# First head of a hybrid retention block: scale folded into the weights, and the first eight row tiles used before the shift is known

### What does this kernel compute?

```python
m = jax.nn.silu(cond) @ w_mod + b_mod            # split into sh, sc, gt
hx = rms_norm(x, norm_g) * (1.0 + sc_x) + sh_x   # (2048, 1024) for one batch element
hc = rms_norm(ctx, norm_g) * (1.0 + sc_c) + sh_c # (256, 1024)
q, k, v, z_a, u, v_g, z_b, g_a, g_b = split(hx @ w_in)
q, k = axial_rope(q / 16), axial_rope(k)         # 4 heads of 256
y_a = head_group_norm(retention_fwd(q, k, v) + retention_bwd(q, k, v)) * silu(z_a)
y_b = chunk_spatial_gating(u, v_g) * silu(z_b)
out = rms_norm(x + gt_x * ((sigmoid(g_a) * (y_a @ w_a) + sigmoid(g_b) * (y_b @ w_b)) @ w_out), final_g)
```

### What does the change do?

The twelve pieces of `w_mod` are cut anew: `wm0` to `wm3` hold the scale of all eight slices, `wm4` to `wm7` the shift. The first eight row tiles are transposed without scale or shift into `xnT`; the scale is multiplied into bf16 copies of the q, k and z weights of head 0 (`wkq`, `wz`) on VectorE, and the q, k products of blocks 0 and 1, the k product of block 2 and the z products of blocks 0 and 1 run on these. The part of the shift enters later: six columns of `W x shift` (`pe_bias`) are added inside the rotary products (`rope`) and in the SiLU. `hxT` of the blocks 0 to 2 is made once the shift is there. Raw q goes to SBUF first. The q products of blocks 2 and 3, and the z products of these blocks, take the place of the eight z groups in the backward pass of head 0, and the rotary products of q of the blocks 1 to 3 (six halves) move into it on VectorE. The loads are ordered anew: GpSimd's queue starts behind row tile 1 with k and q weights, `wm0` to `wm3`, z weights, then behind row tile 9 `wm4` to `wm7` and v weights; the row tiles 8 to 11 are issued when `wm3` has landed and the rest when `wm7` has. The masks (`dve_masks2`) move ahead of the last scale.

```diff
+    hx_dve = {0: (0, 2, 4, 6), 2: (0, 2, 4, 6), 3: (0, 1, 4, 5), 4: (0, 1, 2, 3)}
+    x_slot = list(range(8)) + [0, 1, 2, 3, 0, 1, 4, 8, 0, 1]
+    x_after = {8: 0, 9: 1, 10: 2, 11: 3, 12: 8, 13: 9, 14: 4, 15: 7, 16: 12, 17: 13}
...
     def pe_first(pe, kt):
 
-        src = hxd_done if kt in hx_dve[0] else hxa_done
-        pe.wait_ge(src.sem, src[0, kt])
-        if kt < 7:
-            pe_xtk(pe, kt + 1)
+        pe.wait_ge(ab_done.sem, ab_done["weights", kt // 2])
         for b, s in ((0, "k"), (0, "q"), (1, "k")):
             w = 1 if s == "k" else 0
-            if kt == 0 and b == 0:
-                pe.wait_ge(d_wh[w].sem, d_wh[w][0])
             for half in range(2):
-                last = pe.matmul(ps[pair_bank(0, b, s) + half][:], wh[:, w, kt, half * 128:(half + 1) * 128],
-                                 hxT[:, kt, b * 512:(b + 1) * 512], start=(kt == 0), stop=(kt == 7))
+                last = pe.matmul(ps[pair_bank(0, b, s) + half][:], wkq[:, w, kt, half * 128:(half + 1) * 128],
+                                 xnT[:, kt, b * 512:(b + 1) * 512], start=(kt == 0), stop=(kt == 7))
             if kt == 7:
                 last.then_inc(qk_mm.sem, 1)
...
+    def pe_q1(pe):
+
+        pe.wait_ge(raw_out.sem, raw_out["q0lo"])
+        group(pe, ps[2][:], [(wkq[:, 0, kt, 128:256], xnT[:, kt, 512:1024]) for kt in range(8)]).then_inc(qk_mm.sem, 1)
+
+    def pe_zraw(pe, t):
+
+        dt, tb = divmod(t, 2)
+        if t == 0:
+            pe.wait_ge(ab_done.sem, ab_done["wz"])
+        if t < 3:
+            pe.wait_ge(raw_out.sem, raw_out[("q0hi", "q1lo", "q1hi")[t]])
+        else:
+            pe.wait_ge(xn_done.sem, xn_done[9])
+        group(pe, ps[zraw_bank(t)][:], [(wz[:, kt, dt * 128:(dt + 1) * 128], xnT[:, kt, tb * 512:(tb + 1) * 512])
+                                        for kt in range(8)]).then_inc(z_mm.sem, 1)
+
+    def pe_k2(pe):
+
+        pe.wait_ge(xn_done.sem, xn_done[11])
+        for half in range(2):
+            last = group(pe, ps[2 + half][:], [(wkq[:, 1, kt, half * 128:(half + 1) * 128], hxT[:, kt, 1024:1536])
+                                               for kt in range(8)])
+        last.then_inc(qk_mm.sem, 1)
+
+    def pe_bias(pe):
+
+        pe.wait_ge(ab_done.sem, ab_done["shift", 7])
+        for i in range(6):
+            w, half = (1, 0, 3)[i // 2], i % 2
+            last = group(pe, ps[7][:, 32 + i:33 + i],
+                         [(wh[:, w, kt, half * 128:(half + 1) * 128], bcb[:, kt:kt + 1]) for kt in range(8)])
+        last.then_inc(mod_mm.sem, 1)
...
+    def pe_fill0(pe, n, i):
+
+        if i == 0:
+            if n == 0:
+                pe.wait_ge(rope_mul.sem, rope_mul[0, 3, "k", 1])
+            elif n in (2, 3):
+                pe.wait_ge(ctx_out.sem, ctx_out[0, n - 2])
+            elif n == 4:
+                pe.wait_ge(rope_mul.sem, rope_mul[0, 2, "q", 1])
+            elif n == 6:
+                pe.wait_ge(rope_mul.sem, rope_mul[0, 3, "q", 1])
+        if n < 4:
+            w, half, b = 0, n % 2, 2 + n // 2
+        else:
+            w, half, b = 3, n // 2 - 2, 2 + n % 2
+        for kt in range(4 * i, 4 * i + 4):
+            last = pe.matmul(ps[n % 4][:], wh[:, w, kt, half * 128:(half + 1) * 128], hxT[:, kt, b * 512:(b + 1) * 512],
+                             start=(kt == 0), stop=(kt == 7))
+        if i == 1 and n >= 4:
+            last.then_inc(z_mm.sem, 1)
+        elif i == 1 and half == 1:
...
 
     def pe_start(pe):
+        for t in range(8):
+            pe_xtk(pe, t)
         pe_mod(pe, 0)
-        pe_xtk(pe, 0)
-        for kt in range(8):
-            if kt < 7:
-                pe_mod(pe, kt + 1)
-            pe_first(pe, kt)
-        pe_pair0(pe, 1, "q")
+        pe_first(pe, 0)
+        for j in range(1, 4):
+            pe_mod(pe, j)
+            pe_first(pe, 2 * j - 1)
+            pe_first(pe, 2 * j)
+        pe_first(pe, 7)
+        pe_q1(pe)
+        for t in range(3):
+            pe_zraw(pe, t)
+        for t in range(8, 12):
+            pe_xtk(pe, t)
+        pe_mod(pe, 4)
+        pe_zraw(pe, 3)
+        pe_mod(pe, 5)
+        pe_k2(pe)
+        pe_mod(pe, 6)
+        pe_mod(pe, 7)
...
+    def dve_scale(dve, j):
 
         dve.wait_ge(mod_mm.sem, mod_mm[j])
-        if j < 8:
-            if j == 0:
...
-            dve.scalar_tensor_tensor(out=acol[:, :, j], in0=ps[7][:, 4 * j:4 * j + 2], scalar=b1col[:, j:j + 1],
-                                     in1=colv[:, 24 + j:25 + j].broadcast_to([128, 2]), op0=ALU.add, op1=ALU.mult)
-            dve.tensor_scalar(out=bcol[:, :, j], in0=ps[7][:, 4 * j + 2:4 * j + 4], scalar1=colv[:, j:j + 1], scalar2=None,
-                              op0=ALU.add).then_inc(ab_done.sem, 1)
-        else:
-            g = 2 * (j - 8)
-            dve.tensor_tensor(out=gcol[:, g:g + 2],
-                              in0=ps[4 + j % 2][:, 0:4].rearrange("p (a b) -> p a b", a=2)[:, :, 0],
-                              in1=colv[:, 16 + g:18 + g], op=ALU.add).then_inc(ab_done.sem, 1)
-
...
+    def dve_wz(dve):
+
+        dve.wait_ge(d_wh[3].sem, d_wh[3][0])
+        for kt in range(8):
+            last = dve.tensor_scalar(out=wz[:, kt, :], in0=wh[:, 3, kt, :], scalar1=acol[:, 0, kt:kt + 1],
+                                     scalar2=None, op0=ALU.mult)
...
+    def dve_rows(dve, kt):
+
+        dve.wait_ge(ab_done.sem, ab_done["shift", 4 + kt // 2])
+        dve.tensor_scalar(out=hxT[:, kt, 0:1024], in0=xnT[:, kt, :], scalar1=acol[:, 0, kt:kt + 1],
...
+    def dve_bias(dve):
+
+        dve.wait_ge(mod_mm.sem, mod_mm["bias"])
+        dve.tensor_copy(out=kqz[:], in_=ps[7][:, 32:38]).then_inc(ab_done.sem, 1)
...
-        dve.tensor_tensor(out=rt[:, 1, :], in0=ps[bank + 1][:], in1=(sn, cs)[f], op=ALU.mult).then_inc(rope_mul.sem, 1)
+        if (h, b, s) in unshifted:
+            at = 0 if s == "k" else 2
+            if s == "q":
+                lo, hi = raw[b][:, 0, :], raw[b][:, 1, :]
+            else:
+                lo, hi = ps[bank][:], ps[bank + 1][:]
+            if f == 0:
+                if s == "q":
+                    dve.wait_ge(raw_out.sem, raw_out[f"q{b}hi"])
+                dve.wait_ge(ab_done.sem, ab_done["bias"])
+            dve.scalar_tensor_tensor(out=rt[:, 0, :], in0=lo, scalar=kqz[:, at:at + 1], in1=(cs, sn)[f],
+                                     op0=ALU.add, op1=ALU.mult)
...
-        dve_ab(dve, 7)
+        for j in range(3):
+            dve_scale(dve, j)
+        dve_masks2(dve)
+        dve_scale(dve, 3)
+        dve_wz(dve)
+        dve_xb(dve, 8)
+        dve_xb(dve, 9)
+        dve_xn(dve, 8)
+        dve_xn(dve, 9)
+        dve_xb(dve, 10)
+        dve_xb(dve, 11)
+        dve_xn(dve, 10)
+        dve_xn(dve, 11)
+        dve_shift(dve, 4)
+        dve_rows(dve, 0)
+        dve_shift(dve, 5)
+        dve_rows(dve, 2)
+        dve_shift(dve, 6)
+        dve_shift(dve, 7)
+        dve_rows(dve, 4)
+        dve_rows(dve, 6)
+        dve_bias(dve)
         dve_rope(dve, 0, 0, "k")
         dve_rope(dve, 0, 1, "k")
-        for t in range(8, 12):
+        for kt in (0, 2, 4, 6):
+            dve_rows2(dve, kt)
+        dve_rope(dve, 0, 2, "k")
+        for t in range(12, 16):
             dve_xb(dve, t)
-        dve_rope(dve, 0, 0, "q")
-        dve_rope(dve, 0, 1, "q")
-        dve_hx(dve, 2, 1)
-        dve_xb(dve, 12)
-        dve_xb(dve, 13)
-        dve_rope(dve, 0, 2, "k")
-        dve_xb(dve, 14)
-        dve_xb(dve, 15)
-        dve_rope(dve, 0, 2, "q")
         dve_hx(dve, 3, 0)
         dve_hx(dve, 3, 1)
-        dve_masks2(dve)
+        dve_rope(dve, 0, 0, "q")
         dve_rope(dve, 0, 3, "k")
-        for t in range(16, 18):
-            dve_xb(dve, t)
-        dve_rope(dve, 0, 3, "q")
+        dve_xb(dve, 16)
+        dve_xb(dve, 17)
         dve_hx(dve, 4, 0)
-        dve_hx(dve, 4, 1)
 
...
             if c in (11, 7):
                 dve_kb(dve, h, (c - 7) // 4)
+            if h == 0 and c in (15, 14):
+                dve_rope_half(dve, 0, 2, "q", 15 - c)
+            if h == 0 and c in (10, 9):
+                dve_rope_half(dve, 0, 3, "q", 10 - c)
+            if h == 0 and c in (4, 3):
+                dve_rope_half(dve, 0, 1, "q", 4 - c)
...
-        for j in range(1, 8):
+        for j in range(4):
+            pool_wm(pool, j)
+        pool_wh(pool, 0, 3)
+        pool.wait_ge(d_xs[1].sem, d_xs[1][9])
+        for j in range(4, 8):
             pool_wm(pool, j)
         pool_wh(pool, 0, 2)
-        for s in "kq":
...
     def pool_back(pool, h):
-        if h < H - 1:
+        if h == 0:
+            pool.wait_ge(ctx_mm.sem, ctx_mm[0, 1])
+            pool_wh(pool, 1, 1)
+            pool_wh(pool, 1, 2)
+            pool_wm(pool, 11)
+            pool_rope(pool, 0, 2, "q")
+            pool.wait_ge(qk_mm.sem, qk_mm[0, 3, "q"])
+            pool_wh(pool, 1, 0)
+            pool_rope(pool, 0, 3, "q")
...
         for c in range(3):
             pool_qfb(pool, h, c)
+        if h == 0:
...
```

(83 more changed lines are left out.)

316 lines of the change are left out of this document (200 added, 116 removed).

### Where does the old version spend its time?

The page is one execution under the profiler, slowest core; times in us unless marked ns, Lnnn a source line. Parts: engine busy times, 40 slices in busy tenths (PEclk is TensorE's granted clock), DMA queues, the critical chain, the costliest instruction groups (busy, mean ns, idle before and its releaser), DMA issues.

```text
span 822.1 us, 14784 instructions; the slowest of 8 cores (818.7 to 822.1 us)
## 1 busy us (share of the span) xinstructions
PE 772.1 (94%) x4555; PEld 424.8 (52%) x4640; DVE 440.6 (54%) x747; ACT 413.0 (50%) x891; POOL 324.8 (40%) x415
## 2 busy tenths in 40 slices
PE   0488999999999999999999999999999999999997
PEld 0345656775766666655544445544444444444443
DVE  2247767787877879754524659951111111111676
ACT  6487576778667776876536663321111111111444
POOL 5024425842763467056613366524243412211000
PEclk9999999999999999999999999999999999999999
DMA  8999572225214312751057041001334122210596
GB/s 222 171 228 180 93 118 49 40 41 102 40 28 86 70 27 47 123 103 26 16 103 180 1 69 35 1 26 41 89 78 103 60 42 51 52 52 1 185 300 231
DMA packets 50075, 72.11 MB, mean 88 GB/s; under 512 B 36560, under 2 KB 36688, under 8 KB 48592
## 3 DMA queue, kind: packets, MB, share of 16 engines
q0 software_dynamic: 5760, 29.62, 20.9%
q1 hardware_dynamic: 44096, 41.29, 18.9%
q10 hardware_dynamic: 144, 0.26, 0.1%
HBM read 84.00 MB, written 8.40 MB: 112 GB/s over the span
## 4 chain that ended last, share of the span: by engine, by line
PE 88%; DMA 6%; ACT 2%; issue 1%; DVE 1%; POOL 1%; SPq 0%; ACTq 0%; DVEq 0%; POOLq 0%
PE ps L357 60%; PE ps L527 10%; PE ps L668 7%; PE ps L570 7%; DMA sb_wm<-wm 4%; DMA sb_xs<-x 3%; PE ps L587 2%; PE ps L634 2%; PE ps L757 1%; PE ps L469 1%; ACT sb_junk L807 1%; PE ps L418 0%; DVE sb_xb L1137 0%; POOL sb_wm L1474 0%; DVE sb_rtmp L1190 0%
## 5 line engine op out<-in xcount | busy, mean ns | idle before, releaser
L1434 DVE TENSOR_TENSOR sb_sga<-ps,sb_sga 128x512 f32<-128x512 f32 x32 | 22.1, 692 | 178.0 <-ACT sb_sgb L1098 178.0
L357 PE MATMUL ps<-sb_hxT,sb_w4s 128*128 128x512 bf16 x502 | 115.0, 379 | 0.5
L1097 ACT ACTIVATE sb_sga<-ps 128x512 f32<-128x512 f32 x32 | 19.1, 597 | 179.2 <-PE ps L357 179.2
L1633 POOL TENSOR_TENSOR sb_mT<-sb_sga,sb_sgb 128x512 bf16<-128x512 f32 x32 | 40.4, 1262 | 158.1 <-DVE sb_sgb L1435 158.1
L527 PE MATMUL ps<-sb_hxT,sb_wh 128*128 128x512 bf16 x361 | 86.6, 379 | 0.8
L357 PEld LDWEIGHTS ps<-sb_hxT,sb_w4s 128*128 128x128 bf16 x512 | 50.0, 98 | 60.2
L1498 POOL TENSOR_TENSOR sb_qfb<-sb_q,sb_qdec 128x256 bf16<-128x256 bf16 x64 | 43.0, 672 | 79.0 <-DVE sb_kS L1228 57.9
L1484 POOL TENSOR_TENSOR sb_k<-sb_rtmp 128x512 bf16<-128x512 f32 x32 | 41.3, 1309 | 82.6 <-DVE sb_rtmp L1190 82.6
L570 PE MATMUL ps<-sb_hxT,sb_wh 128*128 128x512 bf16 x246 | 62.2, 379 | 0.5
L357 PE MATMUL ps<-sb_wh,sb_hxT 128*128 128x256 bf16 x512 | 61.6, 275 | 0.4
L357 PE MATMUL ps<-sb_yaT,sb_w4s 128*128 128x512 bf16 x251 | 59.9, 379 | 0.3
(11 more groups left out here) (164 smaller groups left out, 1427.3 us busy)
## 6 DMA issues: line engine op xcount, KB each, us to landing
sb_xs<-x SPq DMA_DIRECT2D x32, 512.0 KB, 7.8
sb_wh<-wh POOLq DMA_DIRECT2D x16, 512.0 KB, 9.5
sb_w4s<-w POOLq DMA_DIRECT2D x8, 1024.0 KB, 9.5
y<-sb_xs SPq DMA_DIRECT2D x15, 512.0 KB, 3.8
sb_wm<-wm POOLq DMA_DIRECT2D x12, 512.0 KB, 20.0
sb_wst<-wout SPq DMA_DIRECT2D x8, 512.0 KB, 7.0
sb_wU<-wB POOLq DMA_DIRECT2D x1, 2048.0 KB, 16.6
sb_wV<-wB POOLq DMA_DIRECT2D x1, 2048.0 KB, 15.4
```

The lines of the kernel that those rows point to most:

```text
L357: last = pe.matmul(out, l, r, start=(i == 0), stop=(i == len(pairs) - 1))
L1633: pool.tensor_tensor(out=mT[:, dtile, tb * 512:(tb + 1) * 512], in0=sga[n % 2][:], in1=sgb[n % 2][:], op=ALU.add).then_inc(m_done.sem, 1)
```

### How fast was the old version?

| | before |
|---|---|
| median of 3 runs | 821.23 us (821.0 to 822.2) |
| the profiled execution, its own time | 823.87 us |
| its span, slowest core | 822.1 us |
| TensorE (PE) busy | 772.1 us, 94% of the span |
| VectorE (DVE) busy | 440.6 us, 54% |
| ScalarE (ACT) busy | 413.0 us, 50% |
| GpSimd (POOL) busy | 324.8 us, 40% |
| TensorE idle, as span less busy | 50 us |

### Faster or slower?

Run time went up by 1.7%.

The changed kernel takes 835.44 us (median of 4 runs, 834.43 to 836.47) against 821.27 us (821.0 to 822.2): it is slower by 14 us, a ratio of 1.0171 with a 95% interval of 1.0153 to 1.0188.

A forecast was written before the change was run, and what follows sets the result against it. The prediction took the load of the modulation weights to bound the kernel where the change acts. It summed 821.2 - 7 (earlier backward pass) + 4 (rotary halves) = 818.2, less a little for z work already done: 817.5 us, range 811.5 to 822.5.

The forecast's parts named there:

- The first step: Before head 0's backward pass: early q, k and z work needs four modulation pieces, not eight; TensorE waited 31.2 us for them.
- The second step: Modulation loads: with 3 MB more ahead, the last shift piece lands near 61 us and the bias is ready near 65.
- The step that failed outright: Behind the bias: about 25 us of work each on TensorE and VectorE, backward pass of head 0 beginning near 95, 7 us earlier.
- The third step: Backward pass of head 0: six moved rotary halves exceed VectorE's slack by about 1 us each; TensorE waits some 4 us longer.
- The other side: Before and in the backward pass: late v weights and row tiles, VectorE's chain ending at 99, halves costing 8 us: 826; slower 0.14.

### Why was the prediction wrong?

The prediction was 817.5 us, with a range of 811.5 to 822.5; the kernel took 835.4, slower by 14 where a gain of 4 was forecast.

- The first step, that TensorE no longer waits for all eight modulation pieces (31.2 us of waits before 130 us), was right, but 22.5 of the 31.2 was the wait for the first piece, which the change does not take away: TensorE now waits 22.3 us for normed row tiles in its place. The eight q and k groups of the first two blocks, four z groups and the k product of block 2 now come ahead of the first v product: q and k of the first two blocks were through at 52.5 us on the slowest core, and none of its waits names a weight piece. What it did not do is start TensorE's products earlier: the first came at 33.6 us, before at 34.0. They now wait for the eighth row tile, which lands late behind the k and q weights. With these weights issued behind the fourth row tile instead of the second the products began at 31.0 us.
- The second step, the last shift piece at 61 us, was near (60.1 to 66.1 by core, 63.3 on the slowest, by the issue that waits for it). That the bias columns follow near 65 was the first miss: they came at 71.2. TensorE's instructions are in a fixed order. It had just stood 2.5 us for a normed row tile (until 61.3 us), and when the piece landed it still had the last z product and the k product of block 2 to do (1.98 and 3.61 us) and two round trips to VectorE of 0.9 each. I had counted the load and not the order.
- The step that failed outright is "I take the backward pass to begin near 95, 7 us earlier": it began at 108.1, 8.6 us later than before. (The forecast of 7 us was reckoned from the slowest core's 102.2; against the median core's 99.5 a start at 95 is 4.5 us earlier.) Of the 13.1 us between 95 and 108.1, 6.2 are the late bias columns and 6.9 the stretch behind them. I had said that TensorE and VectorE would each have about 25 us of work behind the bias, and had taken 30 us for the two in strict order. It took 36.9 from the bias columns, 34.9 of them from the first v product. **The main cause of the outcome is this stretch: everything that needs the shift is piled behind it, in two chains that both end at the context tiles.** One is VectorE's: rotary products, rescaled rows and normed tiles, from 73.8 to 96.6 us almost without a gap on the slowest core. The other is the load of the two context tiles: their buffers are freed by the row tiles 12 and 13 in that same VectorE chain, so it is issued at 85.1 us, beside three weight pieces, and the second tile is read at 98.3, with the DMA engines full from 92 us on. TensorE stands for 5.4 us and then runs its next 16 products in 3.16 us instead of 1.91. Taking both chains away (five rotary products on 8 of 512 columns, the context tiles issued some 17 us earlier) cut the stretch from 34.9 to 27.3 us and the time from 835.4 to 827.5; rotary products alone gave 833.6, context tiles alone 834.2. The narrow rotary products leave out work that the kernel needs, so the 827.5 shows where the time is and not what can be won back. An order that leaves nothing out, with the k and q weights behind the fourth row tile, the masks and ScalarE's squares moved, the bias columns ahead of the k product of block 2 and the context tiles early, took 829.3.
- The granted clock was no term of the sum, and should have been one. From 60 to 112 us it was 0.84 to 0.93 on the eight cores, and 0.97 to 1.00 before. In the trace it falls after TensorE has stood still or has had little but narrow products with waits between: the 80 v products right behind the bias columns took 10.56 us, and 8.90 in a kernel in which the wide k product of block 2 stood between. So the wait of 5.4 us costs nearer 7, with the 1.25 us that the 16 v products behind it take longer. The Trainium skill says in "TensorE: Matmul & The Clock Gate", Part 1, that the array runs at half rate until activity releases the gate and goes back to it after idleness; by that rule a wait that brings the clock down is paid a second time, and the trace agrees with its 3.16 against 1.91 us.
- The third step, that part of the gain is given back in the backward pass, was right, and the number came close partly by luck. I put it at 4 us, though its own terms, six rotary halves at about 1 us over the slack each, make 6; the pass took 25.9 us instead of 22.2, 3.7 more, 0.6 for each half. (The step of about 1.1 us that the slack was taken from is not in the rows given; the trace has 1.08.) With the six rotary halves done on 8 of 512 columns it took 22.0 to 22.2 again, and the kernel 832.2 instead of 835.4.
- The other side was named as late loads, a VectorE chain that ends at 99 and six halves at full cost, for 826. The kinds were right, for the context tiles did land late and the chain ended at 96.6, but it missed that TensorE would stand still behind both and come back slow. It was 9 us short, and the range ended at 822.5.

The sum by what was measured: 8.6 us later into the backward pass and 3.7 in it, 12.3 in the median core. The other 2 of the 14 are the profiled execution of the kernel before, some 1 us longer than its timed ones, and the slowest core's. Without the two chains the backward pass began at 101.2 us, 6.9 earlier. Not settled is how this adds up with the early k and q weights: with them issued behind the fourth row tile it began 4.4 us earlier with both chains in place, so the two are no shares of one sum. The time was then 832.3 and 833.9 us, and 841.1 in an execution in which one core waited for the transposed k. Nor was it tried what the context tiles' load costs without the three weight pieces beside it: moved behind it, they ran beside the transposes of k, VectorE waited 16.6 to 24.0 us for the last of these, and the kernel took 850.2.

### What carries over to other kernels?

When work is brought forward into a load's shadow, write down what still needs the thing that was loading, and sum that for every engine from the moment it lands; work that was spread along the load before (here the rotary products of VectorE) is moved behind it in one heap. Follow each late load to what frees its buffer: a load that hangs on the slow engine's chain makes a second chain beside it, and then an experiment on one of the two can show next to nothing. Before trusting a run that gains nothing, look in its trace for what TensorE waits for now; a new wait of much the same length in the same place suggests that the two have to be removed together.

### What did the runs show of the hardware?

- DMA transposes from SBUF to SBUF landed late beside bulk loads. Of the 32 of k the median takes 2.5 to 2.8 us from issue to landing on every core; the slowest takes 7.1 to 10.6 us in the kernel before, 14.5 to 16.6 in the changed one, and 17.7 to 25.3 with three weight pieces issued at 99 to 102 us and those of head 1 at 108. In the changed kernel VectorE waits 5.1 to 6.5 us for the transposed k of block 3, in that other one 16.6 to 24.0. With the k and q weights behind the fourth row tile one core of eight waited 19.2 us (TensorE 11.6) and seven 5.5 to 7.2. By the Trainium skill, "DMA: Bandwidth & Descriptors", section "Queues, rings and completion order", each DMA engine takes turns between the queues packet by packet. No run here shows the order of the packets, and what makes a transpose lose so much is not shown either.
- The granted clock of TensorE (half speed is 1.2 GHz, full 2.4 GHz) was low also in stretches in which TensorE was fully busy, behind others in which it had been busy for part of the time. In the stretch from the bias columns on, these are windows of the kernel after, on its slowest core (length, busy us of PE, PEld, DVE, ACT and POOL, granted clock, DMA share, GB/s):

```profile
72.00:76.00 4.00, 3.50 (x62) 3.02 (x63) 3.22 (x9) 3.67 (x6) 0.32 (x1) 0.83 0.19 71
76.00:80.00 4.00, 4.00 (x30) 3.19 (x29) 4.00 (x8) 3.82 (x10) 3.88 (x4) 0.75 0.00 0
80.00:84.00 4.00, 4.00 (x39) 3.60 (x37) 4.00 (x7) 3.53 (x9) 1.74 (x2) 1.00 0.02 4
...
96.00:100.00 4.00, 0.00 (x0) 0.00 (x0) 0.63 (x2) 1.51 (x5) 2.40 (x2) 0.81 1.06 169
100.00:104.00 4.00, 2.88 (x22) 2.57 (x23) 2.75 (x6) 1.50 (x5) 0.00 (x0) 0.50 1.27 201
```

TensorE was busy 4.00 of 4 us from 76 to 80 with 0.75 granted. What lay ahead was 16 products of two columns and 48 of one, each group behind a wait of 0.86 us, and from 70 to 73 us TensorE was busy for 1.3 of 3 us. Whether the narrow products or the idle time brought the clock down is not shown. After the idle stretch from 95.7 it ran the whole window from 100 to 104 at 0.50.
